# Seven block products for eight in part of a decoder layer's gate and up projections

### What does this kernel compute?

```python
def conv_ffn(h, conv_hist, w_gate, w_up, conv_w, conv_b, w_down):
    gt = h @ w_gate
    ext = jnp.concatenate([conv_hist.astype(gt.dtype), gt], axis=1)
    c = conv_b
    for j in range(CONV_W):
        c = c + ext[:, j:j + L] * conv_w[j]
    f = jax.nn.gelu(c, approximate=True) * (h @ w_up)
    return f @ w_down, ext[:, L:]

def decoder_layer(...):
...
    x = x + rmsnorm(mix, lp['g_mix_post'])
    f, new_conv = conv_ffn(rmsnorm(x, lp['g_ffn_pre']), conv_hist, lp['w_gate'], lp['w_up'],
                           lp['conv_w'], lp['conv_b'], lp['w_down'])
    x = x + rmsnorm(f, lp['g_ffn_post'])
```

### Which lines change?

In chunks 2 to 11, units 0, 3 and 7 of each group of eight are computed as a 2x2 block product with seven multiplications in place of eight. For each such unit VectorE makes four 128x128 sums of weight blocks, ScalarE and VectorE split them in high and low parts, and TensorE runs 7 x 3 matmuls. The sums of the activations (t_hi, t_lo) are made once, in the first chunk's down projection. Seven products and one further block lie in eight PSUM half-bank slots; at the end of a group VectorE adds them together. So that activations can be added before the product, they are normalised once (x2 scaled by rstd and gain in place, and split again); the residual x2 is written to yT in DRAM before, and read back in the last chunk. The loops over the groups of a chunk are unrolled on ScalarE, TensorE and VectorE. Besides, the value stage of the sample attention takes whole pages for its second half, its small products move from ps_a to ps_b, and the first unit of the kernel takes its products in another order.

```diff
+SEVEN = (0, 3, 7)
...
+        def sum_hi(act, c, x):
+            n, b, q, x, l = seven_next(c, x)
+            act.wait_ge(s_sum, n + 1)
...
+            act.activation(s_hi[:, b], s_raw[:, :, :], ACT.Copy).then_inc(s_hi_ready, 1)
+        def sums(dve, c, x):
...
+            dve.drain()
+            dve.wait_ge(w_loaded[x % RING], 16 * (q + x // RING + 1))
+            dve.tensor_tensor(s_raw[:, 0:2], r[:, 0].rearrange("p (a n) -> p a n", a=2),
+                              r[:, 1].rearrange("p (a n) -> p a n", a=2), ALU.add)
+            dve.tensor_tensor(s_raw[:, 2], gate0, up0, ALU.subtract)
+            dve.drain()
+            dve.tensor_tensor(s_raw[:, 3], s_raw[:, 0], up0, ALU.subtract)
+            dve.tensor_tensor(s_raw[:, 1], s_raw[:, 1], s_raw[:, 0], ALU.subtract)
+            dve.drain().then_inc(s_sum, 1)
+        def sum_lo(dve, c, x):
+            dve.wait_ge(s_hi_ready, n + 1)
+            dve.tensor_tensor(s_lo[:, b], s_raw[:, :, :], s_hi[:, b].bitcast(F32), ALU.subtract).then_inc(s_ready, 1)
...
             # TensorE
+            def seven_unit(c, j, u):
+                pe.wait_ge(lo_ready, 4 * q + x + 1)
+                pe.wait_ge(s_ready, 12 * c - 12 + l + 1)
...
+                terms = {1: (w(0, 1), a(even, 0)), 6: (sm(3), t(1, 1)), 5: (sm(0), t(0, 0)), 7: (sm(2), t(0, 1)),
+                         2: (w(1, 1), a(odd, 0)), 3: (sm(1), a(odd, 1)), 4: (w(1, 0), t(1, 0))}
+                order = (1, 6, 7, 2, 5, 3, 4) if i == 0 else (1, 6, 5, 7, 2, 3, 4)
...
+                    for y, (ww, aa) in enumerate(((wh, ah), (wh, al), (wl, ah))):
+                        mm = pe.matmul(seven_bank[k][:, 0:HN], ww, aa, start=i == 0 and y == 0, stop=i == 2 and y == 2)
...
+                    for j in range(CH):
+                        for u in range(8):
+                            (seven_unit if u in SEVEN else eight_unit)(c, j, u)
...
+                def down_units(d):
+                    for k in range(4):
+                        if not first and k < 2 and isinstance(d, int):
+                            pe.wait_ge(seven_free, 7 * (c * CH - 1) + (7 if k else 4))
...
             # VectorE
+            def seven_group(c, j, end):
+                for u in range(8):
+                    x = 8 * j + u + LEAD
+                    if seven_next(c, x):
+                        sums(dve, c, x)
+                    split_lo(dve, q, x)
+                    if seven_next(c, x):
+                        sum_lo(dve, c, x)
...
+                dve.tensor_tensor(second_sum, ps[:, 0, 1, 0:HN], first_sum, ALU.add).then_inc(seven_free, 1)
+                dve.drain()
+                dve.wait_ge(seven_done, 6 * n + 3)
+                dve.tensor_tensor(later, ps[:, 1, 1, 0:HN], second_sum, ALU.add)
+                dve.wait_ge(seven_done, 6 * n + 4)
+                dve.tensor_tensor(second_sum, ps[:, 1, 0, 0:HN], second_sum, ALU.add).then_inc(seven_free, 1)
+                dve.wait_ge(seven_done, 6 * n + 5)
+                dve.tensor_tensor(f_buf[:, 0:HN], ps_a[:, 0, 0:HN], first_sum, ALU.add).then_inc(seven_free, 1)
+                dve.drain()
+                dve.tensor_tensor(first_sum, ps[:, 1, 1, 0:HN], second_sum, ALU.add).then_inc(seven_free, 1)
+                dve.wait_ge(seven_done, 6 * n + 6)
+                dve.tensor_tensor(later, ps_a[:, 1, 0:HN], later, ALU.add).then_inc(seven_free, 1)
+                dve.wait_ge(unit_used, 4 * q + 8 * j + 8)
+                dve.tensor_tensor(g_ext[:, 2:2 + HN], ps_b[:, 0, 0:HN], second_sum, ALU.add).then_inc(seven_free, 1)
+                dve.drain()
+                dve.tensor_tensor(g_ext[:, 2 + HN:2 + SEQ], ps_b[:, 1, 0:SEQ - HN], first_sum[:, 0:SEQ - HN], ALU.add)
+                dve.tensor_tensor(g_ext[:, 2 + SEQ:CEXT].rearrange("p (b n) -> p b n", b=DB)[:, :, 2:CSEG],
...
+                dve.drain().then_inc(g_ready, 1)
+                dve.sem_inc(acc_free, 2)
+                gate_rest(F, j, end)
...
             # ScalarE
+                def seven_group(j, end):
+                    for u in range(8):
+                        split_hi(act, 2 * j + q0, u + LEAD)
+                        if seven_next(c, 8 * j + u + LEAD):
+                            sum_hi(act, c, 8 * j + u + LEAD)
+                    act.wait_ge(seven_done, 6 * n + 1)
+                    act.activation(first_sum, ps[:, 0, 0, 0:HN], ACT.Copy).then_inc(seven_first, 1)
+                    ff_gate(g0 + j, F, end)
+                    f_part(F, j)
...
             # GpSimd, before the feed-forward stage
+            pool.dma_start(yT[:, :, :], x2[:, :, :]).then_inc(x2_kept, 16)
...
             # SyncE, last chunk
+                sp.dma_start(x2[:, 4 * i:4 * i + 4], yT[:, 4 * i:4 * i + 4]).then_inc(x2_back, 16)
```

More of the change, by code:

```diff
@@ L113, in value_position @@
 def value_position(R):
-    return 36 + R * 25 // 16 if R < 16 else 61 + (R - 16) * 34 // 48
+    if R < 32:
+        return 36 + R * 25 // 16 if R < 16 else 61 + (R - 16) * 11 // 16
+    return 72 + (R - 32) // 2 * 22 // 15
 PAGE_ORDER = sorted([(key_position(m), 0, m) for m in range(64)] + [(value_position(R), 1, R) for R in range(64)])
@@ L133, in loaded_by @@
 def loaded_by(i):
-    return sum(64 if kind else 32 for p, kind, x in PAGE_ORDER[i % 4:i + 1:4])
+    return sum(64 if kind and x < 32 else 32 for p, kind, x in PAGE_ORDER[i % 4:i + 1:4])
 def score_at(p):
@@ L211, in build @@
         assert 4 * 512 <= CH * NT
+        t_hi = [nc.alloc_sbuf_tensor_at(f"t_hi{i}", [P, 2, NT], F32R, offset=base2 + 4 * NT * 2 * T_HOME[i]) for i in range(3)]
+        t_lo = [nc.alloc_sbuf_tensor_at(f"t_lo{i}", [P, 2, NT], F32R, offset=base2 + 4 * NT * 2 * SEVEN[i]) for i in range(3)]
+        s_hi = nc.alloc_sbuf_tensor_at("s_hi", [P, 2, 4, P], F32R, offset=base2 + 4 * NT * 10)
+        s_lo = nc.alloc_sbuf_tensor_at("s_lo", [P, 2, 4, P], F32R, offset=base2 + 4 * NT * 12)
         scratch = sb("scratch", [P, 4, CEXT])
+        first_sum, second_sum = scratch[:, 3, 0:HN], scratch[:, 3, HN:NT]
         win = scratch[:, :, :].rearrange("p a n -> p (a n)")[:, 0:2 * EXT].rearrange("p (s n) -> p s n", s=2)
@@ L252, in build @@
         k_dec = sb("k_dec", [P, NH, NS])
+        s_raw = nc.alloc_sbuf_tensor_at("s_raw", [P, 4, P], F32, offset=base_q)
+        assert nc.sbuf_base - base_q >= 4 * 4 * P
         gate4 = sb("gate4", [P, DB, 2])
@@ L335, in build @@
         end_done = sem("end_done")
+        x2_kept = sem("x2_kept")
+        x2_back = sem("x2_back")
+        x2_scaled = sem("x2_scaled")
+        norm_hi = sem("norm_hi")
+        norm_lo = sem("norm_lo")
+        t_raw = sem("t_raw")
+        t_hi_done = sem("t_hi_done")
+        t_ready = sem("t_ready")
+        s_sum = sem("s_sum")
+        s_hi_ready = sem("s_hi_ready")
+        s_ready = sem("s_ready")
+        seven_done = sem("seven_done")
+        seven_first = sem("seven_first")
+        seven_free = sem("seven_free")
         end_free = sem("end_free")
@@ L405, in kept_split_lo, with seven_next @@
                               ALU.subtract).then_inc(lo_ready, 1)
+        def seven_next(c, x):
+            if x >= 4 * Q_CH:
+                c, x = c + 1, x - 4 * Q_CH
+            j, u = divmod(x, 8)
+            if j >= CH or u not in SEVEN:
+                return None
+            l = 3 * j + SEVEN.index(u)
+            return 12 * c - 12 + l, l % 2, c * Q_CH + Q_FF, x, l
+        def sum_hi(act, c, x):
+            n, b, q, x, l = seven_next(c, x)
+            act.wait_ge(s_sum, n + 1)
+            act.wait_ge(unit_used, 4 * q + (8 * ((l - 2) // 3) + SEVEN[(l - 2) % 3] + 1 if l >= 2 else -16))
+            act.activation(s_hi[:, b], s_raw[:, :, :], ACT.Copy).then_inc(s_hi_ready, 1)
+        def sums(dve, c, x):
+            n, b, q, x, l = seven_next(c, x)
+            r = w_raw[:, x % RING]
+            gate0, up0 = r[:, 0, 0:P], r[:, 0, P:2 * P]
+            dve.drain()
[8 more added lines that the diff above has]
+        def sum_lo(dve, c, x):
+            n, b, q, x, l = seven_next(c, x)
+            dve.wait_ge(s_hi_ready, n + 1)
+            dve.tensor_tensor(s_lo[:, b], s_raw[:, :, :], s_hi[:, b].bitcast(F32), ALU.subtract).then_inc(s_ready, 1)
         def tile_done(eng, G, mt, q, k):
@@ L463, in load_values @@
             def load_values(R):
-                i, n, r = R // 32, R // 16 % 2, R % 16
                 turn = VALUE_TURN[R]
+                if R >= 32:
+                    r, j = divmod(R - 32, 2)
+                    if r % 8 == 0 and j == 0:
+                        sp.load(vg, by_half[:, 4:8, r // 8, :])
+                    sp.wait_ge(page_used, turn - 3)
+                    for q in (0, 1):
+                        page = sp.snap(vg[8 * (2 * j + q) + r % 8], min_val=0, max_val=N_PHYS - 1)
+                        sp.dma_start(pages[:, 2 * (turn % 4) + q], vcache[bass.ds(page, 1)].rearrange("a p n -> p (a n)"))\
+                            .then_inc(page_loaded[turn % 4], 16)
+                    return
+                n, r = divmod(R, 16)
```

(188 more changed lines are left out.)

38 lines of the change are left out of this document (26 added, 12 removed).

### What did one profiled run look like?

How to read it: one execution, slowest core, us unless ns; L and a number is a source line. 1 busy time by engine, 2 the same in 40 slices (tenths; PEclk the granted TensorE clock), 3 DMA queues, 4 the chain that set the end, 5 groups by cost and what they waited for, 6 DMA issues and landing times.

```text
span 2450.5 us, 52789 instructions
## 1 busy us (share of the span) xinstructions
PE 2404.0 (98%) x20558; PEld 2324.2 (95%) x20558; DVE 1155.3 (47%) x1992; ACT 746.3 (30%) x1363; POOL 67.1 (3%) x235
## 2 busy tenths in 40 slices
PE   8999999999999999999999999999999999999996
PEld 8999888777999999999999999999999999999996
DVE  6634434345447754343444444444443443434347
ACT  5212322322446432222222222222222222222234
POOL 3000000000000000000000000000000000000000
PEclk9999999999999999999999999999999999999998
DMA  5499899997555323332232332323232323323332
GB/s 179 151 389 349 297 340 352 349 351 242 204 174 156 108 86 86 87 89 86 81 94 77 98 85 87 90 86 87 85 90 81 94 77 95 89 86 89 87 106 82
DMA packets 176373, 362.77 MB, mean 148 GB/s; under 512 B 19681, under 2 KB 23778, under 8 KB 175746
## 3 DMA queue, kind: packets, MB, share of 16 engines
q1 hardware_dynamic: 174178, 353.04, 44.4%
q0 software_dynamic: 2080, 8.14, 0.8%
HBM read 349.00 MB, written 12.10 MB: 147 GB/s over the span
## 4 chain that ended last, share of the span: by engine, by line
PE 92%; DVE 3%; DMA 2%; ACT 1%; DVEq 1%; issue 1%; SPq 0%; ACTq 0%
PE ps_acc L963 32%; PE ps_a L963 16%; PE ps_b L963 16%; PE ps_acc L940 12%; PE ps_acc L1025 4%; PE ps_a L1160 2%; PE ps_a L1091 2%; DMA w_raw<-units 1%; PE ps_b L1129 1%; DVE w_lo L381 1%; PE ps_acc L1303 1%; PE ps_a L940 1%; PE ps_b L940 1%; PE ps_b L1114 1%; ACT w_hi L375 1%
## 5 line engine op out<-in xcount | busy, mean ns | idle before, releaser
L381 DVE TENSOR_TENSOR w_lo<-w_raw,w_hi 128x512 fp32r<-128x512 f32 x764 | 523.1, 696 | 882.5 <-ACT w_hi L375 878.5
L375 ACT ACTIVATE w_hi<-w_raw 128x512 fp32r<-128x512 f32 x764 | 469.5, 628 | 1064.2 <-PE ps_acc L963 460.1
L963 PE MATMUL ps_acc<-act_hi,w_hi 128*128 128x272 f32 x1440 | 299.4, 289 | 13.8 <-DVE act_lo L1385 8.0
L963 PE MATMUL ps_acc<-act_lo,w_hi 128*128 128x272 f32 x1440 | 299.2, 289 | 0.0
L963 PE MATMUL ps_acc<-act_hi,w_lo 128*128 128x272 f32 x1440 | 297.5, 288 | 0.0
L963 PEld LDWEIGHTS ps_acc<-act_hi,w_hi 128*128 128x128 f32 x1440 | 226.6, 189 | 14.3 <-DVE w_lo L381 14.3
L963 PEld LDWEIGHTS ps_acc<-act_hi,w_lo 128*128 128x128 f32 x1440 | 227.5, 189 | 0.0
L963 PEld LDWEIGHTS ps_acc<-act_lo,w_hi 128*128 128x128 f32 x1440 | 227.1, 189 | 0.0
L940 PE MATMUL ps_acc<-act_hi,w_hi 128*128 128x272 f32 x832 | 185.3, 304 | 3.2 <-DVE scratch L1396 2.1
L940 PE MATMUL ps_acc<-act_hi,w_lo 128*128 128x272 f32 x832 | 172.7, 289 | 0.0
L940 PE MATMUL ps_acc<-act_lo,w_hi 128*128 128x272 f32 x832 | 172.7, 289 | 0.0
(11 more groups left out here) (330 smaller groups left out, 4327.7 us busy)
## 6 DMA issues: line engine op xcount, KB each, us to landing
w_raw<-units SPq DMA_DIRECT2D x780, 256.0 KB, 2.6
region<-kcache SPq DMA_DIRECT2D x128, 512.0 KB, 6.3
region<-vcache SPq DMA_DIRECT2D x256, 256.0 KB, 5.7
region<-xT SPq DMA_DIRECT2D x8, 544.0 KB, 6.6
region<-xT SPq DMA_DIRECT2D x4, 1088.0 KB, 8.6
yT<-region SPq DMA_DIRECT2D x8, 340.0 KB, 2.4
ext_out<-region POOLq DMA_DIRECT2D x8, 339.5 KB, 7.1
kT_out<-scratch POOLq DMA_DIRECT2D x8, 272.0 KB, 6.3
```

The lines of the kernel that those rows point to most:

```text
L375: act.activation(w_hi[:, s], w_raw[:, s], ACT.Copy).then_inc(hi_ready, 1)
L381: dve.tensor_tensor(w_lo[:, s], w_raw[:, s], w_hi[:, s].bitcast(F32), ALU.subtract).then_inc(lo_ready, 1)
L963: mm = pe.matmul(banks(mt, odd)[:, n, 0:HN], w[:, s, i, cols], half(a[:, kt], n), start=kt == 0 and w is w_hi and a is hi, stop=kt == 2 * ...
```

### How fast was the old version?

| | us |
|---|---|
| median of 3 runs | 2450.18 (2447.66 to 2455.24) |
| profiled execution, its own time | 2452.33 |
| its span in the profile | 2450.5 |
| TensorE (PE) busy | 2404.0 (98%) |
| VectorE (DVE) busy | 1155.3 (47%) |
| ScalarE (ACT) busy | 746.3 (30%) |
| granted TensorE clock, mean | 0.993 |

### What was expected?

The prediction took TensorE to bound the gate and up stage outright. From 2450 us it took 45 for matmuls and 1 for the opening unit, added 90 for stalls and 16 for down projections: 2510, shaded to 2505, range 2432 to 2528.

### Did it help?

Run time went up by 4.8%.

| | before | after |
|---|---|---|
| median, us | 2450.51 (2447.66 to 2455.24) | 2570.24 (2568.36 to 2574.69) |
| ratio, 95% interval | | 1.048 (1.0466 to 1.0494) |
| span of the profiled execution | 2450.5 | 2569.4 |
| TensorE busy | 2404.0 (98%) | 2416.8 (94%) |
| matmuls | 20558 | 20198 |

The change makes the kernel 4.8% slower. The 360 matmuls are gone, and yet TensorE is busy for longer, a first sign that some of those left run more slowly.

What follows compares the result with a forecast made beforehand.

Steps and rivals of the forecast that it cites:

- The saving: Gate and up groups, chunks 2 to 11: 360 matmuls removed from TensorE's path, 45 us less.
- The stall: At unit 3 behind a group's end: ready at T + 11.7, TensorE there at T + 8.65; 3.0 us, 30 transitions, 90 us.
- Its parts: Behind a group's end: PSUM sums 4.1 us, conv starting at T + 3.1, then conv, GELU and f unchanged at 5.94 us.
- The wait ahead of a down projection: Into nine down projections TensorE waits some 1.8 us more, for PSUM and then the last f: 16 us.
- the sum: Whole kernel: 2450 less 45 saved, plus 90 stalls, plus 16 down projections, less 1 opening unit, 2510 us.
- the shading: Whole kernel: 2510 us lowered to 2505, because overlapping drains would shorten the chain behind a group's end.
- The microsecond that the opening unit was to gain: First unit of the kernel: its reordered products can gain about a microsecond, entered as -1.
- The strongest way to the other side: Group ends: PSUM sums overlap, short tail, unit 3 ready within three units; 45 us stay, 2407 us; faster given 0.20.

### Why was the prediction right in direction and wrong in size?

The main cause of the slowdown is the order of VectorE's work behind a group's end. (In chunks 2 to 11 TensorE works through groups of eight weight units, numbered 0 to 7, four groups to a chunk; units 0, 3 and 7 use seven products.) VectorE adds up seven products out of PSUM, then does conv, GELU and f, and only then the weight sums that TensorE needs for unit 3 of the next group. TensorE stalls for 2.1 to 2.9 us at 30 places, and at 23 of them its clock is then granted at half for 3.4 us. With nothing changed but the choice of units (0, 4 and 7 in place of 0, 3 and 7) the kernel took 2467.25 us instead of 2570.24, 103 us less; with one split moved ahead of conv as well it took 2443.53 us, slightly less than the kernel before.

What was right:

- The saving. 360 matmuls fewer at 0.125 us are 45 us, 4.5 us a chunk, and where no stall is left inside the groups most of it is seen: in the kernel with both alterations TensorE is busy for 140.6 us of a chunk against 144.4 before.
- The stall. The prediction put the sums for unit 3 at 11.7 us after a group's end, TensorE's arrival at 8.65, and so a stall of 3.0 us at 30 transitions, 90 us. In the trace the low part of the sums was done at 11.6 us and TensorE stood still for 3.0 us there. Over all 30 the idle time is 77 us by the waits view, some 82 us from one matmul's start to the next. Its parts were a little off and nearly cancelled: conv began 2.7 us after the group's end and not 3.1, but conv, GELU and f then took 6.2 us and not 5.9.
- The wait ahead of a down projection, 1.3 us shown against 1.8 foreseen, 9 times.

The step that failed is the last one, the sum: "2450 - 45 + 90 + 16 - 1 = 2510 us". The measured 2570 us lie 60 above it and beyond the range's upper end of 2528. It charges a stall with its own length alone, where the fall of the clock added 46 us, and it puts the unrolled loops at nothing, where they cost 16 to 17.

- The clock. At 23 of the 30 stalls at unit 3, and 7 of the 8 at a chunk's start, the granted clock was 0.50 (1.2 GHz) for 3.4 us, once for twice that, and matmuls started 0.226 us apart: 31 x 1.5 us = 46 us. The Trainium skill ("TensorE: Matmul & The Clock Gate", Part 1) lists these two levels, the lower for an array that was idle and the higher for a busy one, and the trace agrees, with 0.50 and 1.00. The trace of before already had such falls, ahead of chunk 2, and the prediction did not use them. There TensorE stalled for 2.8 us up to 647.7 and for 1.8 us up to 816.6, and each time the clock was at half for 3.4 us; stalls of 2.5 and 2.6 us that ended at 860.4 and 866.3 left it at 1.00. The windows view of before:

```profile
645.00:646.00 1.00, 0.00 (x0) 0.00 (x0) 0.00 (x0) 0.00 (x0) 0.00 (x0) 1.00 0.70 254
648.00:649.00 1.00, 1.00 (x6) 1.00 (x6) 0.88 (x2) 0.80 (x2) 0.00 (x0) 0.50 0.43 41
...
818.00:819.00 1.00, 1.00 (x6) 1.00 (x6) 1.00 (x3) 0.00 (x0) 0.00 (x0) 0.50 0.72 213
861.00:862.00 1.00, 1.00 (x10) 1.00 (x9) 1.00 (x2) 0.00 (x0) 0.00 (x0) 1.00 0.95 227
```

That the drop belongs to the stalls was shown from both sides: when the stalls at unit 3 shrank to 0.7 us or less, 4 low stretches were left of 30, all at a chunk's start; when stalls of 2.4 to 3.1 us were put in the kernel before, with eight products throughout, it took 101 us more and had 8 low stretches where there were none.
- The loop body. The loops over groups are unrolled inside the loop over chunks, and at its jump back TensorE waits: 8 times 1.7 to 2.3 us, 16 us by the waits view and 17 from one matmul's start to the next. The kernel before with nothing but its loops unrolled had the same 8 waits and took 15 us more. The Trainium skill ("Runtime: NRT & Kernel Launch", Instruction fetch mechanics) says that a taken branch to code outside a small buffer has to wait for a fetch. The trace is in line with it: no instruction packet in one chunk of the rolled kernel, 10 in one of the unrolled. That the unrolling brings the wait is shown; that the wait is one for instructions is not.

With these the difference closes. In chunks 2 to 11: -45 for matmuls, +82 for stalls at unit 3, +17 at chunk starts, +13 ahead of down projections, +46 for the clock, and about 5 because the first matmul behind a pause is followed 0.22 us later instead of 0.125. That is 118 us; the traces differ by 118.2. Set against the prediction's sum, the clock, the chunk starts and the slow first matmuls are 68 us that it does not have, and its stalls and down projections are 11 us too dear; nearly all of the 60 us by which it was low.

The prediction also shaded 2510 to 2505 because drains might overlap. The sums out of PSUM did end sooner than estimated, but the stall still measured 3.0 us at the place read in the trace and 2.7 on average, and the shading went the wrong way. The microsecond that the opening unit was to gain did not come: chunk 2 began at 978.4 us and not at 978.1. The strongest way to the other side, that unit 3 is ready in time and all 45 us stay (2405 us by these numbers, where it says 2407), did not happen; even with every stall inside the groups gone, only 9 us were left (2443.53 against 2452.81), since the waits at a chunk's start and ahead of down projections take most of the rest.

What stays open is why the clock falls behind one stall and not behind another of the same length: 23 of 30 in the changed kernel, at 2.1 to 2.9 us, and 8 of 30 in the kernel before with its splits delayed, at 2.4 to 3.1. Length alone does not decide it: in the changed kernel the stall in a chunk's second group and that in its fourth are both 2.5 us in nine chunks of ten, and it fell at 4 of the former and 9 of the latter. Whether the wait at a chunk's start is one for instructions is open too. And the wait ahead of the down projections was read from the trace alone; no run took it away.

### What carries over to other kernels?

When TensorE is the bound at 98% and a change moves work from it to an engine that is half idle, ask when that work is due and not how much there is: here VectorE, busy for 57% of the time, had 40% to spare, and TensorE still stood for 80 us, because the sums for unit 3 stood behind a tail of 8.9 us and were ready at 11.6, while TensorE had work for 8.65. A stall of two to three microseconds on TensorE can cost half as much again through its clock. And an unrolled body inside a loop that still jumps back has a price of its own, here 2 us at each jump.

### What did the runs show of the hardware beyond what was expected?

- The granted clock fell to half at stalls of only 1.8 to 3.1 us, in chunks 2 to 11 always for 3.4 us or twice that. The fall came in the stall's last 0.8 us (in the changed kernel at 1039.9 us for a stall that ended at 1040.3) or up to 1.4 us into the matmuls that followed (at 1511.0 for a stall that ended at 1510.6, at 1606.5 for one that ended at 1605.4). None of the 9 waits of 1.3 us in the changed kernel was followed by one.
- The clock fell without a stall too. In the kernel before it was at half for 6.8 us from 565.2 us, in the attention stage. TensorE waits for nothing there, but it had run matmuls 16 and 32 columns wide for 4 us:

```profile
561.76 1.96 PE L1214 MATMUL ps_a<-cst,region 128*128 128x16 f32 x16
563.65 2.29 PE L1208 MATMUL ps_a<-q_dec,region 32*128 32x32 f32 x16
```

- The jump back of a loop whose body had been unrolled held TensorE for about 2 us, in kernels with 10 instruction packets in a chunk where the rolled one has none; the profile puts this wait down to "issue" in one kernel and to a split finished long before in another.
